# A hybrid decoder layer on eight cores: a new order for the first stages, x tiles on GpSimd's queue, weights, tables and states laid out by channel

## Chip, cores and metric

One Trainium2 chip, all eight cores, each with the same program and its own part of the batch: one prompt sequence of 2048 tokens and 16 sample sequences of 8 tokens (128 rows). The metric is the device time in microseconds of the slowest core. The engines of a core are TensorE (PE in the profile), VectorE (DVE), ScalarE (ACT), GpSimd (POOL) and SyncE (SP). Times inside the kernel are counted from the start of the profiled span.

## What is computed

One layer, bf16 matmuls and fp32 elsewhere:

```python
h = rmsnorm(x, norm1_g)
q, k, v, g, B, C, xt = split(h @ w_in)            # seven blocks of 512 columns
q, k = rotary(q), rotary(k) * 128 ** -0.5         # 4 heads of 128
o, R_new = retention(q, k, v, decay per head)     # chunks of 128 tokens, state R per head
o_ret  = silu(g) * groupnorm(o) * ret_gn_g
u = C * xt                                        # short conv over 3 tokens, per channel
o_conv = B * (w0 * u[t-2] + w1 * u[t-1] + w2 * u[t])
x = x + concat(o_ret, o_conv) @ w_out
h2 = rmsnorm(x, norm2_g)
x = x + (silu(h2 @ w_gate) * (h2 @ w_up)) @ w_down
y = rmsnorm(x, norm_f_g)
```

Outputs are y for prompt and sample, the last two rows of u (convp, convs) and the retention states (retp, rets) of both. The sample starts from given states (sconv, sret).

## The kernel before

Tokens are cut into 17 tiles of 128 rows: 16 of the prompt, in mixer groups 0 to 3 of four tiles, and the sample as tile 16, "group 4". All five engines walk through one list of stages, WORK, written by hand as text and expanded by `_work()`: each word is a letter, a group and a count (`Q0*4`: the next four Q stages of group 0), and `R1.23` is step 3 of the retention of tile 2 in group 1. Each engine does its own part of a stage, in the order of the list, and waits on semaphores for the others. A stage has no cost in the list; the order alone decides. The list is FIRST (group 0), MIDDLE (a template used for groups 1 and 2, with the sample's stages in the slots of group 1), LAST (group 3), DRAIN, then the feed-forward part. The letters:

- X: square sum of an x tile (ScalarE, `square`, L696), power for 1/rms (POOL, L1091 and L1093). Y: normalised tile hb0 (VectorE, L893); on SP the next x tile, tables and states are loaded here. P: transposes into h1T on TensorE for tiles 0 to 5 and the sample (L509), copied out by ScalarE (L738); other tiles are transposed by SP's DMA (L1217).
- K: on POOL the next load of w_in or w_out, cast from fp32 to bf16 in the DMA (L1068, L1121), in the order of LOADS: BQ and BK in two halves each, then BV, BG, BC, BX, BB, then w_out.
- q, k: first half (4 matmuls of 512 columns) of a tile's q or k projection, when only half a block has come; Q: the rest of it or a whole projection of 8; G, C: gate and conv blocks, by channel, 8 matmuls each over the group's 512 tokens (C runs through block C, X and B for each of four channel chunks in group 0: first four times C, then four times X, then four times B). G4 and C4 are the sample's, 32 matmuls of 128 columns.
- Rotations of q and k: two products on VectorE (L913, L915), difference and sum on POOL (L1135, L1136). v is copied out and scaled by ScalarE (L748).
- R, steps 0 to 4: qkT by transposes (by SP's DMA from group 1 on, L1253), scores (L596), output and state (L606 to L612) with statistics on VectorE (L852, L858) and POOL's `head_norm`, normalised copy `on` (ScalarE, L719), transposes of it and gating (VectorE, L867).
- S4: thirteen steps of the sample's retention, with J4 (POOL: memset of qm, masked values Vblk). Z4: the sample's conv state turned by TensorE (L529) into us. V: the new conv state turned by TensorE (L579), copied by VectorE and stored.
- s: filler matmuls into pS on TensorE (L534). B, N, M, H: output projection, residual, second norm, stores. F, D: feed-forward matmuls (L492, L683), E and U: final norm and stores.

TensorE writes projections into four banks (pb) in turn: a matmul group waits until the bank of the group four earlier has been emptied. SP issues its DMAs in three passes over the list: `at_once`, `soon` (4 stages later) and `later` (10 later). It stops at each wait. At R.0 of tile 4 it does this:

```python
sp.wait_ge(qk_done, max(RO[t, BQ], RO[t, BK]) + 1)
if t == 4:
    sp.wait_ge(s_full, SO[SMP] + 1)
else:
    sp.wait_ge(o_full, OO[t - 1] + 1)
sp.dma_start_transpose(out=qkT[:, :, :], in_=qk_tok[...])
```

The third to fifth x tile (tiles 2, 3 and the sample) go into xr0, xr1 and Rf0; SP loads the third at the start, the fourth after the first hb and the fifth after the second. After the fifth it waits for block BV and then loads two tiles more.

Of the kernel before, what the change touches and what calls it, by code (L numbers as in the profile page):

```python
# [9 lines left out]
ALU = mybir.AluOpType  # L10

D = 1024
# [32 lines left out]
LOADS = ((BQ, 0, 4), (BQ, 4, 8), (BK, 0, 4), (BK, 4, 8), (BV, 0, 8), (BG, 0, 8), (BC, 0, 8), (BX, 0, 8), (BB, 0, 8))  # L45
# [77 lines left out]
def _count():  # L123
# [4 lines left out]
    def b(key):  # L128
        bank[key] = len(bank)

    for st, g, k in WORK:
# [5 lines left out]
        elif st == "Z":  # L137
            b("z")
# [12 lines left out]
        elif st == "V":  # L151
            b(("v", g))
# [82 lines left out]

def build_program():
# [1170 lines left out]
```

## Time and profile before

| | |
|---|---|
| median of 3 runs | 834.2 us (834.2 to 834.44) |
| the profiled execution's own time | 835.1 us |
| its span, slowest core (core 1) | 833.5 us |
| spans of the eight cores | 830.3 to 833.5 us |
| TensorE busy | 800.2 us (96%) |
| VectorE, ScalarE, GpSimd busy | 372.5, 204.3, 180.5 us |
| DMA packets, bytes | 118090, 115.94 MB |

The span runs from the first to the last instruction of a core; 1.6 us of the execution's time lie around it. Busy time of TensorE counts its matmuls, also those that run slower for want of clock. Idle time of an engine is put down to what released it. The granted clock is 0.997 to 0.999 on all cores.

### The profile page before, as it was taken

What the parts mean: (1) busy time and instruction counts of PE and PEld (TensorE: products, weight loads), DVE (VectorE), ACT (ScalarE), POOL (GpSimd) and SP (SyncE); (2) the same over time, 40 slices, a digit from 0 to 9 for tenths busy, and PEclk for the clock granted to TensorE, in tenths of its full rate; (3) what the DMA queues carried; (4) which work ended last, traced back from release to release, by engine and by line L of the source; (5) the groups of instructions that cost most, each with busy time, mean ns of one, the idle gap of its engine ahead of it and who ended that gap; (6) DMA issues with size and microseconds to landing.
All of it is one profiled execution on the core that took longest, in us unless ns stands there. A gap on an engine that the chain in (4) does not pass through costs nothing.

```text
span 833.5 us, 13704 instructions; the slowest of 8 cores (830.3 to 833.5 us)
## 1 busy us (share of the span) xinstructions
PE 800.2 (96%) x4444; PEld 402.4 (48%) x4444; DVE 372.5 (45%) x704; ACT 204.3 (25%) x440; POOL 180.5 (22%) x291
## 2 busy tenths in 40 slices
PE   6899999899999999999999999999999999999996
PEld 2345545444444544444555554444444465564652
DVE  1635877976884687432322322222411422322323
ACT  4166234234232323121011011111211211211211
POOL 4643254545433443100110100000000100000001
PEclk9999999999999999999999999999999999999998
DMA  8999948668758879998898994650400130400301
GB/s 189 173 182 234 179 102 209 217 145 170 223 127 140 169 201 221 190 198 163 186 175 221 163 179 153 114 177 26 166 12 2 75 101 1 151 2 26 127 1 77
DMA packets 118090, 115.94 MB, mean 139 GB/s; under 512 B 45123, under 2 KB 99907, under 8 KB 118022
## 3 DMA queue, kind: packets, MB, share of 16 engines
q1 hardware_dynamic: 75158, 74.95, 34.1%
q0 software_dynamic: 37968, 26.74, 24.6%
q10 hardware_dynamic: 4896, 13.37, 4.2%
q8 instruction: 39, 0.64, 0.3%
q14 instruction: 29, 0.24, 0.1%
HBM read 95.84 MB, written 35.72 MB: 158 GB/s over the span
## 4 chain that ended last, share of the span: by engine, by line
PE 84%; DVE 4%; DMA 4%; issue 3%; POOL 2%; ACT 1%; DVEq 0%; ACTq 0%; POOLq 0%
PE pb L492 60%; PE pb L683 19%; DMA w_in<-w_in 4%; DVE Ccp L876 1%; PE pT L509 1%; POOL grstd L1105 1%; DVE hb L1033 1%; DVE u L951 1%; PE pS L534 1%; DVE Ccp L873 0%; PE pb L500 0%; PE pb L637 0%; DVE oT L867 0%; ACT junk L696 0%; PE pS L596 0%
## 5 line engine op out<-in xcount | busy, mean ns | idle before, releaser
L492 PE MATMUL pb<-h2T,gu 128*128 128x384 bf16 (+1 forms) x1760 | 326.2, 347 | 0.0
L492 PEld LDWEIGHTS pb<-h2T,gu 128*128 128x128 bf16 x1760 | 172.2, 98 | 151.8
L1039 DVE TENSOR_TENSOR aT<-pb,sgg 128x384 bf16<-128x384 f32 (+1 forms) x110 | 67.2, 611 | 229.6 <-PE pb L492 228.9
L819 ACT ACTIVATE sgg<-pb 128x384 bf16<-128x384 f32 (+1 forms) x110 | 58.6, 532 | 314.5 <-PE pb L492 311.9
L492 PE MATMUL pb<-h1T,w_in 128*128 128x512 bf16 x512 | 117.8, 379 | 3.9 <-ACT v_tok L748 1.9
L683 PE MATMUL pb<-wdnB,aT 128*128 128x512 bf16 x476 | 103.6, 379 | 0.0
L1091 POOL TENSOR_SCALAR ms<-ss 128x1 f32<-128x1 f32 x50 | 12.4, 248 | 389.9 <-ACT junk L696 389.4
L1046 DVE TENSOR_TENSOR xr<-pb,xr 128x512 f32<-128x512 f32 x68 | 47.0, 692 | 107.6 <-PE pb L683 107.6
L492 PE MATMUL pb<-w_in,h1T 128*128 128x512 bf16 x336 | 78.2, 379 | 3.8 <-ACT h1T L738 1.6
L492 PEld LDWEIGHTS pb<-h1T,w_in 128*128 128x128 bf16 x512 | 48.5, 98 | 59.6 <-issue 6.2
L683 PEld LDWEIGHTS pb<-wdnB,aT 128*128 128x128 bf16 x476 | 46.6, 98 | 55.8
L696 ACT ACTIVATE junk<-xr 128x1024 bf16<-128x1024 f32 x35 | 37.0, 1057 | 137.9 <-DVE xr L1046 92.8
L683 PE MATMUL pb<-wdnA,aT 128*128 128x512 bf16 x272 | 59.5, 379 | 0.0
L492 PE MATMUL pb<-w_out,oT 128*128 128x512 bf16 x256 | 59.0, 379 | 0.0
L492 PEld LDWEIGHTS pb<-w_in,h1T 128*128 128x128 bf16 x336 | 32.2, 98 | 42.4 <-issue 5.8
L683 PEld LDWEIGHTS pb<-wdnA,aT 128*128 128x128 bf16 x272 | 26.6, 98 | 31.8
L1135 POOL TENSOR_TENSOR qk_tok<-ra,rm 128x256 bf16<-128x256 f32 x34 | 30.3, 892 | 48.2 <-DVE rm L915 47.6
L492 PEld LDWEIGHTS pb<-w_out,oT 128*128 128x128 bf16 x256 | 24.5, 98 | 28.6 <-issue 0.7
L719 ACT ACTIVATE on<-pO,gnmr,grstd 128x128 bf16<-128x128 f32 x68 | 25.6, 460 | 41.0 <-POOL gnmr L1107 22.1
L1025 DVE TENSOR_TENSOR xr<-pb,xr 128x512 f32<-128x512 f32 x34 | 23.3, 689 | 21.8 <-PE pb L492 21.1
L913 DVE TENSOR_TENSOR ra<-pb,cs_sb 128x512 f32<-128x512 f32 x34 | 23.4, 687 | 19.2 <-PE pb L492 13.4
L1093 POOL TENSOR_TENSOR rstd<-ms,mhalf 128x1 f32<-128x1 f32 x50 | 29.2, 584 | 7.4
(122 smaller groups left out, 591.8 us busy)
## 6 DMA issues: line engine op xcount, KB each, us to landing
xr<-x_s SPq DMA_DIRECT2D x34, 512.0 KB, 6.9
xr<-x SPq DMA_DIRECT2D x19, 512.0 KB, 5.2
x_s<-xr ACTq DMA_DIRECT2D x17, 512.0 KB, 4.4
x_s<-xr SPq DMA_DIRECT2D x17, 512.0 KB, 3.6
y<-xr SPq DMA_DIRECT2D x16, 512.0 KB, 2.9
xin<-x SPq DMA_DIRECT2D x14, 512.0 KB, 5.5
gu<-w_gate POOLq DMA_DIRECT2D x11, 512.0 KB, 8.8
gu<-w_up POOLq DMA_DIRECT2D x11, 512.0 KB, 13.5
```

Of the source, the lines that this page charges most:

```text
L492: ins = pe.matmul(bk[:, 0:N], lhsT=lhsT, rhs=rhs, start=(i == 0), stop=(i == len(chunks) - 1))
L683: ins = pe.matmul(bk[:, :], lhsT=aT[:, a_slot(g, fc), s * 128:(s + 1) * 128], rhs=wd[:, fc - f0, half * 512:(half + 1) * 512], start=(fc = ...
L696: act.activation(out=junk[:, :], in_=src, func=AF.Square, scale=1.0 / 32.0, accum_out=ss[:, c:c + 1]).then_inc(sq_done[kind], 1)
L719: ins = act.activation(out=on[:, h * 128:(h + 1) * 128], in_=pO[:, h, :], func=AF.Identity, scale=grstd[:, h:h + 1], bias=gnmr[:, h:h + 1])
L819: act.activation(out=sgg[n % 2][:, 0:N], in_=bk[:, 0:N], func=AF.Silu).then_inc(free_sem(("f", g, fc, 0)), 1)
L913: dve.tensor_tensor(out=ra[i % 2][:, :].rearrange("p (h t d) -> p h t d", h=4, t=2), in0=ps4, in1=cos, op=ALU.mult)
L1025: dve.tensor_tensor(out=part, in0=bk[:, :], in1=part, op=ALU.add).then_inc(free_sem(("o", t, half)), 1)
L1039: dve.tensor_tensor(out=aT[:, a_slot(g, fc), 0:N], in0=bk[:, 0:N], in1=sgg[FO[g, fc] % 2][:, 0:N], op=ALU.mult).then_inc(free_sem(("f", g, ...
L1046: dve.tensor_tensor(out=part, in0=bk[:, :], in1=part, op=ALU.add).then_inc(free_sem(("d", g, s, half)), 1)
L1091: mark(pool.tensor_scalar(out=ms[:, c:c + 1], in0=ss[:, c:c + 1], scalar1=EPS, scalar2=None, op0=ALU.add))
L1093: pool.tensor_tensor(out=rstd[:, c:c + 1], in0=ms[:, c:c + 1], in1=mhalf[:, 0:1], op=ALU.pow).then_inc(rs_done[kind], 1)
L1135: pool.tensor_tensor(out=dst[:, :, 0, :], in0=ra4[:, :, 0, :], in1=rm4[:, :, 0, :], op=ALU.subtract)
```

## The change

- **Order.** MIDDLE is gone. FIRST, SECOND and THIRD write out the stages of groups 0 to 2 and the sample's one by one; LAST's part from `Q3 A0` on and DRAIN are the same sequence as before, cut at other places. Stage s falls from 12 to 1, and a new filler w, twice, stands at the very start (identity by identity, 512 columns, into bank 3).
- **x tiles.** LOADS holds the numbers 2, 3 and 4 behind BQ's first half; POOL loads these x tiles in its own queue at K stages, and SP no longer does.
- **Layouts.** The host puts w_in and w_out into blocks whose DMA rows are 1024 fp32 (4 KB) where they were 512; sret and rets by head and channel, rows of 8 states by 128 (4 KB) where they were 512 B; the conv states by channel, so that Z is a copy on VectorE and V only a store. Seven small tables (sig, geps, two masks, gngT, cwT, m1c) become one, `tab`.
- **End.** The last output tile's second half is done in two matmul groups of 256 columns; VectorE multiplies it by gfb ahead, ScalarE scales it by 1/rms and issues its store, while VectorE and SP do the first half.

```diff
-LOADS = ((BQ, 0, 4), (BQ, 4, 8), (BK, 0, 4), (BK, 4, 8), (BV, 0, 8), (BG, 0, 8), (BC, 0, 8), (BX, 0, 8), (BB, 0, 8))
+LOADS = ((BQ, 0, 4), 2, 3, 4, (BQ, 4, 8), (BK, 0, 4), (BK, 4, 8), (BV, 0, 8), (BG, 0, 8), (BC, 0, 8), (BX, 0, 8), (BB, 0, 8))
-FIRST = ("K0*4 Y0 X0 K0*2 Y0 P0 X0*2 Y0 s0*8 P0 s0*4 q0 P0 X0 Y0 q0*2 K0 X4 Q0*2 P0 Y4 Q0*2 k0*2 P4 k0 Q4 Q0*4 K0*3 Q0 R0.00 "
-         "Q0 R0.01 Q4 R0.02 "
-         "Q0 R0.10 Z4 Q4 G0 X1 Q0 R0.03 K0 C0 R0.11 G0 X1 Y1 R0.12 Y1 R0.20 C0 G0 P1 R0.21 G0 R0.13 X1 R0.04 C0 P1 G4 "
-         "R0.22 C0*3 X1 R0.30 Y1 R0.31 R0.14 C0 R0.23 C0*3 R0.32 C0 R0.24 P1 R0.33 Y1 C0 P1 ")
-MIDDLE = ("Xm Pm Qn*2 {0} Pm J4 Qn*2 {2} Rn.00 {1} {0} Ym {2} Xm Gn Qn Gn*2 Rn.01 Ym Bo Qn Rn.02 Bo No*2 Bo*2 Mo Rn.10 J4 "
-          "{2} S4 Rn.11 Qn Rn.03 Mo Gn Rn.12 S4 Xm Rn.20 Pm Qn Bo Ho Bo Rn.13 No Ym Rn.04 Cn Bo Qn Xm J4 Rn.14 Ho Qn Rn.21 "
-          "Mo Cn Qn No Cn Bo Rn.22 S4 Rn.30 Cn Rn.23 Mo Cn Qn Ho Rn.24 Rn.31 Cn Ym Cn J4 Ho Rn.32 Cn*3 Rn.33 S4 Cn Rn.34 Cn "
-          "Pm ")
+FIRST = ("Y0 K0 w0 K0 X0 Y0*2 K0*2 w0 K0 P0 X0 K0 X0 K0 q0 X0 K0*3 P0 s0 q0 K0 X4 Y0 P0 Q0*2 P0 q0 Q0*2 k0 Y4 k0*2 Q0*3 "
+         "K0*2 P4 Q0 Q4 R0.00 Q0 R0.01 Q4*2 R0.10 Q0 R0.02 X1 G0 Z4 Q0 Y1 G0 X1 R0.03 R0.11 Q0 P1 Y1 C0*2 R0.12 R0.20 "
+         "G0*2 R0.13 X1 R0.04 R0.21 C0*2 K0 P1 Y1 R0.22 C0*2 G4 Q1 R0.30 C0 R0.31 R0.14 C0 R0.23 X1 C0*2 R0.32 R0.33 J4 "
+         "R0.24 C0 Y1 X2 C0 Q1*2 S4 P2 R1.00 Q1*2 C4 R0.34 Y2 S4 C4 G1 Q1 P1 ")
+SECOND = ("X2 P1 Y2 R1.01 B0 G1*2 B0 N0 R1.02 M0 N0 R1.10 B0 P2 B0 C4 S4 J4 R1.03 R1.11 Q1 M0 G1 S4 R1.20 J4 R1.12 R1.04 "
+          "X2 Q1 B0 C1 Y2 N0 R1.13 P2 H0 B0 C1 Q1 B0 X2 R1.14 M0 H0 Q1*2 R1.21 B0 C1 S4 R1.30 N0 R1.22 C1 R1.23 Y2 C1 M0 "
+          "J4 Q1 P3 R1.31 C1 X3 Q2 S4 P2 R1.24 R1.32 P3 C1*2 H0 P3 C1*3 R1.33 Y3 C1 J4 Q2 X3 Q2 R1.34 G2 H0 B1 Q2 R2.00 Y3 "
+          "G2 ")
+THIRD = ("Q2 R2.01 Q2 B1 X3 R2.02 Q2 B1 N1 J4 B1 N1 S4 R2.10 M1 R2.11 G2*2 M1 Q2 R2.03 S4 R2.20 R2.12 Q2 N1 R2.13 J4 H1*2 "
+         "B1*2 R2.04 Q2 Y3 B1 C2 M1 R2.14 Q2 H1 R2.21 C2 N1 B1 C2 R2.22 S4 M1 C2 R2.30 X3 R2.23 C2 Q2 R2.24 H1 J4 C2 "
+         "R2.31 C2 Y3 R2.32 C2*3 R2.33 S4 C2 Q3 P3 C2 R2.34 G3 Q3*2 A0 S4 G3*2 Q3 B2 G3 L0 Q3 R3.00 S4 Q3 ")
...
-            text += "D%d*2 " % g + "D{0} E{0} D{0} U{0} ".format(g) * (n - 1) + "E%d " % g
-    text += "U9"
+        if g < 9:
+            text += "D%d*2 " % g + "D{0} E{0} D{0} U{0} ".format(g) * (n - 1) + "E%d " % g
+    text += "D9*3 E9 D9 U9 D9 E9 U9 D9*2 E9 U9"
...
-                    pe.wait_ge(sc_in, 16)
-                    bk, done = bank_for("z")
...
+                elif stage == "w":
+                    pe.matmul(banks[3][:, :], lhsT=identb[:, :], rhs=identb[:, :].unsqueeze(1).to_broadcast([128, 4, 128]),
+                              start=True, stop=True)
...
+                elif stage == "U" and T[k] == CLOSING:
+                    c = 2 * NT + CLOSING
+                    act.wait_ge(last_done, 2)
+                    act.wait_ge(rs_done[2], NT)
+                    act.activation(out=xr[3][:, 512:1024], in_=xr[3][:, 512:1024], func=AF.Copy,
+                                   scale=rstd[:, c:c + 1]).then_inc(last_done, 1)
+                    act.wait_ge(last_done, 3)
+                    act.dma_start(out=y_d[CLOSING * 128:(CLOSING + 1) * 128, 512:1024], in_=xr[3][:, 512:1024]).then_inc(y_out[3], 16)
...
+                    dve.wait_ge(sc_in, 16)
+                    dve.wait_ge(tab_in, 16)
+                    settle()
+                    mark(dve.tensor_copy(out=us[:, :, 0:2], in_=convT[:, :, :].rearrange("p c (b j) -> p (c b) j", j=2)))
...
+                    if g == 9 and s == 2 and half:
+                        drained(dve, ("d", g, s, half))
+                        dve.tensor_tensor(out=xr[3][:, c], in0=part, in1=gfb[:, c], op=ALU.mult).then_inc(last_done, 1)
...
             def load_w_in(blk, c0, c1):
-                pool.dma_start(out=w_in[blk][:, c0:c1, :],
-                               in_=w_in_d[c0 * 128:c1 * 128, blk * 512:(blk + 1) * 512].rearrange("(kc p) n -> p kc n", p=128)
+                pool.dma_start(out=w_in[blk][:, c0:c1, :].rearrange("p (q c) n -> p q (c n)", c=2),
+                               in_=w_in_d[blk, c0 // 2:c1 // 2].rearrange("q p n -> p q n")
                                ).then_inc(half_in[blk] if c1 < 8 else w_in_in[blk], 16)
+            def load_x(i):
+                dst, arrived, _ = x_buf(i)
+                t = BY_X[i]
+                pool.dma_start(out=dst, in_=x_d[t * 128:(t + 1) * 128, :]).then_inc(arrived, 16)
...
                 elif stage == "K" and k < len(LOADS):
-                    load_w_in(*LOADS[k])
+                    if isinstance(LOADS[k], int):
+                        load_x(LOADS[k])
+                    else:
+                        load_w_in(*LOADS[k])
...
                     if i == 0:
-                        load_x(3)
                         load_cs(0)
                     elif i == 1:
-                        load_x(4)
                         load_cs(2)
                         sp.wait_ge(w_in_in[BQ], 16)
-                        for dst, src in ((sig[:, :, :], sig_d), (geps[:, :, :], geps_d)):
-                            sp.dma_start(out=dst, in_=src).then_inc(decay_in, 16)
...
+                        sp.dma_start(out=tab[:, :], in_=tab_d).then_inc(tab_in, 16)
+                        sp.dma_start(out=convT[:, :, :], in_=sc_d).then_inc(sc_in, 16)
...
-                sp.dma_start(out=Rf[it % 2][:, :, :], in_=sr_d[b0:b0 + HB, h, :, :].rearrange("b d v -> d b v")
+                sp.dma_start(out=Rf[it % 2][:, :, :], in_=sr_d[h, it % 2]).then_inc(rf_in[it % 2], 16)
...
                 elif stage == "V":
-                    drained(sp, ("v", g))
+                    sp.wait_ge(convT_done, 1 if g == 4 else 2)
```

## Rows read from the trace of the kernel before

**Rows 1.** The page, busy time: share of the span and instructions of TensorE.
```profile
PE 800.2 (96%) x4444; PEld 402.4 (48%) x4444; DVE 372.5 (45%) x704; ACT 204.3 (25%) x440; POOL 180.5 (22%) x291
```

**Rows 2.** Busy time by stretch: from:to, length, each engine's busy us, PEclk, DMA share, GB/s.
```profile
0.00:12.30 12.30, 4.76 (x12) 1.96 (x13) 1.51 (x2) 4.77 (x8) 6.26 (x14) 1.00 0.75 174
12.30:56.70 44.40, 38.30 (x208) 17.91 (x208) 20.23 (x34) 18.14 (x39) 25.38 (x39) 1.00 1.12 189
56.70:113.80 57.10, 52.01 (x388) 29.28 (x389) 39.28 (x98) 25.55 (x54) 18.59 (x31) 1.00 0.99 183
113.80:188.80 75.00, 72.01 (x465) 35.73 (x464) 61.14 (x125) 26.64 (x69) 36.63 (x52) 1.00 0.68 175
188.80:263.80 75.00, 72.02 (x448) 35.35 (x447) 56.24 (x125) 25.36 (x64) 31.83 (x49) 1.00 0.76 172
...
825.40:833.50 8.10, 0.05 (x1) 0.00 (x0) 3.30 (x4) 0.72 (x2) 0.84 (x2) 0.71 0.34 130
```

**Rows 3.** Chain that ended last: start us, length, what.
```profile
22.29 34.22 DMA w_in<-w_in
...
277.23 0.99 PE pb L579 x8
```

**Rows 4.** DMA queue 0 in 50 to 60 and in 330 to 340 us: packets, MB, share.
```profile
q0 software_dynamic: 1468, 1.48, 110.6%
...
q0 software_dynamic: 2345, 1.18, 109.2%
```

**Rows 5.** Queue 1 in 20 to 30 us; issues with time to landing (10 to 20 us), timeline.
```profile
q1 hardware_dynamic: 1002, 0.83, 35.7%
...
w_in<-w_in POOLq DMA_DIRECT2D x1, 1024.0 KB, 39.7
xr<-x SPq DMA_DIRECT2D x1, 512.0 KB, 8.0
...
8.46 1.85 POOL L1068 DMA_DIRECT2D w_in<-w_in  x2
...
39.50 0.95 SPq L1193 DMA_DIRECT2D xin<-x  x2
```

**Rows 6.** Timeline of the start: start us, length, instruction, [idle before <- releaser].
```profile
12.31 3.57 PE L534 MATMUL pS<-h1T,identb 128*128 128x512 bf16 x8 [1.27 <-ACT h1T L738]
...
16.67 1.03 PE L534 MATMUL pS<-h1T,identb 128*128 128x512 bf16 x4
16.93 1.02 ACT L738 ACTIVATE h1T<-pT 128x1024 bf16<-128x1024 bf16 x1 [2.49 <-PE pT L509]
17.54 1.03 PE L541 MATMUL pb<-w_in,h1T 128*128 128x512 bf16 x4
...
24.05 0.61 PE L509 MATMUL pT<-identb,hb 128*128 128x128 bf16 x8 [0.94 <-DVE hb L893]
...
56.75 1.89 PE L492 MATMUL pb<-h1T,w_in 128*128 128x512 bf16 x8 [1.49 <-DMA w_in<-w_in]
```

**Rows 7.** Timeline of TensorE, groups 0 and 1; then landing times of qkT's DMAs.
```profile
79.75 0.38 PE L596 MATMUL pS<-qkT 128*128 128x128 bf16 x4 [1.37 <-ACT qkT L772]
...
93.13 3.61 PE L492 MATMUL pb<-w_in,h1T 128*128 128x512 bf16 x16 [1.36 <-DVE oT L971]
...
106.94 1.89 PE L492 MATMUL pb<-h1T,w_in 128*128 128x512 bf16 x8 [1.88 <-ACT v_tok L748]
...
162.04 0.38 PE L509 MATMUL pT<-identb,on 128*128 128x128 bf16 x4 [1.70 <-ACT on L719]
...
DMA to landing us min/median/max: 3.1/3.4/6.5
```

**Rows 8.** Timeline of the tail.
```profile
825.62 0.69 DVE L1046 TENSOR_TENSOR xr<-pb,xr 128x512 f32<-128x512 f32 x1 [2.33 <-PE pb L683]
...
826.41 0.63 ACT L829 ACTIVATE junk<-xr 128x512 bf16<-128x512 f32 x1 [2.19 <-DVE xr L1046]
...
828.37 1.42 DVE L1053 SCALAR_TENSOR_TENSOR xr<-xr,rstd,gfb_sb 128x512 f32<-128x512 f32 x2 [0.86 <-POOL rstd L1165]
```

More of the change, by code:

```diff
@@ L1 @@
+import itertools
 import numpy as np
@@ L114, in dstep, with dcols @@
 def dstep(g, k):
+    if g == 9 and k == 6:
+        return 2, 2
     return (k % 4, k // 4) if g == 0 else (k // 2, k % 2)
+def dcols(g, s, part):
+    if g == 9 and s == 2:
+        return (slice(0, 512), slice(512, 768), slice(768, 1024))[part]
+    return slice(part * 512, (part + 1) * 512)
 def ffn_range(g):
@@ L573, in tensor_program @@
                               [(w_in[blk][:, kc, cc * 128:(cc + 1) * 128], h1(g)[:, kc, :]) for kc in range(8)], N)
-                elif stage == "V":
-                    nr = 32 if g == 4 else 2
-                    bk, done = bank_for(("v", g))
-                    pe.wait_ge(convT_done, 1 if g == 4 else 2)
-                    for cc in range(4):
-                        ins = pe.matmul(bk[0:nr, cc * 128:(cc + 1) * 128], lhsT=convT[:, cc, 0:nr], rhs=identf[:, :],
-                                        start=True, stop=True)
-                    ins.then_inc(done, 1)
                 elif stage == "R":
@@ L676, in tensor_program @@
                     wd = wdnA if g < 5 else wdnB
+                    part = dcols(g, s, half)
                     if g in (0, 5):
@@ L682, in tensor_program @@
                             drained(pe, ("f", g, max(fc, f1 - 3), 1))
-                        ins = pe.matmul(bk[:, :], lhsT=aT[:, a_slot(g, fc), s * 128:(s + 1) * 128],
-                                        rhs=wd[:, fc - f0, half * 512:(half + 1) * 512], start=(fc == f0), stop=(fc == f1 - 1))
+                        ins = pe.matmul(bk[:, 0:part.stop - part.start], lhsT=aT[:, a_slot(g, fc), s * 128:(s + 1) * 128],
+                                        rhs=wd[:, fc - f0, part], start=(fc == f0), stop=(fc == f1 - 1))
                     ins.then_inc(done, 1)
@@ L824, in scalar_program @@
                         act.wait_ge(*prior.pop())
-                        for half in range(2):
+                        for half in range(3):
                             drained(act, ("d", g, k, half))
-                            part = slice(half * 512, (half + 1) * 512)
-                            c = 2 * NT + t if half == 0 else 3 * NT
+                            part = dcols(g, k, half)
+                            c = 2 * NT + t if half == 0 else 3 * NT + half - 1
                             act.activation(out=junk[:, part], in_=xr[k][:, part], func=AF.Square, scale=1.0 / 32.0,
@@ L1044, in vector_program @@
                     dve.wait_ge(xb_in[s], 16 * IO[g, s])
-                    part = xr[s][:, half * 512:(half + 1) * 512]
-                    dve.tensor_tensor(out=part, in0=bk[:, :], in1=part, op=ALU.add).then_inc(free_sem(("d", g, s, half)), 1)
+                    c = dcols(g, s, half)
+                    part = xr[s][:, c]
+                    dve.tensor_tensor(out=part, in0=bk[:, 0:c.stop - c.start], in1=part, op=ALU.add
+                                      ).then_inc(free_sem(("d", g, s, half)), 1)
+                    if g == 9 and s == 2 and half:
+                        drained(dve, ("d", g, s, half))
+                        dve.tensor_tensor(out=xr[3][:, c], in0=part, in1=gfb[:, c], op=ALU.mult).then_inc(last_done, 1)
                 elif stage == "U":
@@ L1051, in vector_program @@
                     c = 2 * NT + t
-                    for part in (slice(0, 512), slice(512, 1024)) if t == CLOSING else (slice(0, 1024),):
-                        dve.scalar_tensor_tensor(out=xr[k][:, part], in0=xr[k][:, part], scalar=rstd[:, c:c + 1],
-                                                 in1=gfb[:, part], op0=ALU.mult, op1=ALU.mult).then_inc(y_done, 1)
+                    part = slice(0, 1024)
+                    if t == CLOSING:
+                        part = slice(0, 512)
+                    dve.scalar_tensor_tensor(out=xr[k][:, part], in0=xr[k][:, part], scalar=rstd[:, c:c + 1],
+                                             in1=gfb[:, part], op0=ALU.mult, op1=ALU.mult).then_inc(y_done, 1)
         def gpsimd_program(pool):
@@ L1348, in sync_program @@
             for s in range(4):
[L1349 removed]
+                sp.wait_ge(y_out[s], 16 * (sum(s < len(T) for T in FFN) + int(s == 3)))
             for q in (cvp_out, cvs_out, rp_out):
```

149 lines of the change are left out of this document (56 added, 93 removed).

## Prediction, made before the changed kernel was run

> **What bounds the kernel now.** The page comes first: TensorE is busy 800.2 of 833.5 us [rows 1], so only two things can move the time: TensorE work taken out, and its 33.3 us of idle time. The table of stretches says where that idle time lies (length less TensorE's busy time) [rows 2]: 7.5 us in the first 12.3, then 6.1 up to 56.7 us, 5.1 in the rest of the first group, 3.0 in group 1, 3.0 in group 2, and 8.05 after the last matmul. That leaves 0.6 us for the 561 us between 263.8 and 825.4, where nothing can be won but by taking out matmuls.
>
> The chain of waits names the owner of the start: one 34.2 us piece of DMA, the load of w_in's block C, issued at 22.29 us and landed at 56.5, ahead of TensorE's first work on it at 56.75 [rows 3]. The 16 DMA engines are full all the while: their mean share in 12.3 to 56.7 us is 1.12 [rows 2]. Landings: block V by 39.5 us, when SP passes its wait on it and issues the next x tiles; block G 39.7 us after its issue (about 9.4 us, the second of the pair at 8.46), so 49.1; block C 56.5 [rows 3 to 5].
>
> TensorE's own timeline gives the start's other half. The twelve matmuls of stage s are filler, 4.4 us. The first eight go at 446 ns for 512 columns, which is the 1.2 GHz level, though the granted clock is 1.00; the last four at 215 ns, the 2.4 GHz level, after 4.4 us of nearly unbroken work. First real projection at 17.54 us, fourth tile transposed at 24.05 after a wait of 0.94 for its hb, first C at 56.75 [rows 6].
>
> The stalls of groups 0 to 2 each have a name [rows 7]: 1.37 us for qkT (R0.30 and R0.31 stand with no TensorE work between them), 1.36 for a bank that VectorE empties late, 1.88 for v_tok (ScalarE waits for qm's memset, which POOL does after four rotations), and in group 1 1.70 for on, in front of R1.24; the other 1.3 of group 1's 3.0 are three short waits behind VectorE at the sample's state products, just before. Group 2 repeats all four of them 75.0 us later.
>
> **The change, part by part.**
>
> **1. Rows of 4 KB for w_in.** A block was 1024 packets of 2 KB read, 1 KB written; it becomes 512 of twice the size. With the queue full, 1468 such packets moved in 10 us, 109 ns each on one of 16 engines; packets of half the size moved 2345 in 10 us, 68 ns [rows 4]. So 41 ns for the second KB and 27 fixed: 4 KB would take 191 ns, a block 6.1 us where it takes 7.0. Bounds: nothing gained, if the bytes set the pace; 3.5 us a block, if a packet took its 109 ns whatever its size. I take 0.9, the straight line through the two rows. The saving has accumulated to 2.6 us at V, 3.5 at G, 4.4 at C.
>
> **2. One table for seven small ones, and states by channel.** The 1002 packets of the hardware queue in 20 to 30 us took 35.7% of 16 times 10 us, 57 us [rows 5]. About 870 of them are the tables' (128 rows each), some 40 ns apiece: 35 us, 2.2 on each engine. The new pair is 256 packets, about 1.0. Gain 1.2 us, in front of V. The retention states' rows grow from 512 B to 4 KB; they are read and written beside TensorE work, and no stall of TensorE names them [rows 7]: nothing.
> Together V lands at 35.7, G at 44.4, C at 50.9.
>
> **3. Third to fifth x tile on POOL.** The same bytes. SP issued the fourth tile only after the first hb, and it was normalised late: its hb was ready for the transposes at 24.05. Now x tile 3 goes out early and tiles 4 and 5 after the first power, at about 9 us, ahead of BQ's second half, which needs some 13 us of DMA time in front of it and lands near 18. ScalarE now squares the fourth tile at about 14.5 before it copies the second, so its hb follows the third's at once and it is transposed near 20.3 instead of 24.05. What is queued behind POOL's powers is now the loads: the second half of BQ behind the first power (8.5 us), BK's halves behind the second and third (about 14 and 16 us), V behind the fourth (18). The DMA engines still hold work then: up to 17 or 18 us for the bytes issued by 11. So nothing lost, while that cover lasts; without it each us POOL is late is a us on every block.
> The Trainium skill's page "DMA: Bandwidth & Descriptors" (Issuing engines are not separate DMA queues) says that transfers of every issuer share the same 16 engines, so the move itself buys no bandwidth. The fourth tile, issued on SP beside four queued halves of w_in, landed in 8.0 us, where w_in's blocks took over 30; that agrees with sharing [rows 5]. By the same page (Queues, rings and completion order) an engine alternates between queues, so SP's tile passed the weights and POOL's must stand in line; the sum would be the same, since here only BQ's first half, 3 us, stands ahead of it.
>
> **4. TensorE from the second tile to the first C.** It starts when h1T of tile 2 is there, 17.95 us [rows 6]. Up to the new list's first C there are 133 matmuls of 512 columns (28.7 us at 215.5 ns), six transposes of 0.45 and 0.9 of retention: 32.3. Only two fillers stand early, so the work starts at the 1.2 GHz level; if TensorE is as long at it from here as the old one was from 12.3 us, 4.4 us, 2.2 us are lost. One more, an estimate, for short waits for rotations and copies such as make up much of the 6.1 us there. First C at 53.5 us; V (needed at 37) and G (needed at 45 to 46) are in. The old kernel was at 56.75 there and had still to do a G, a transpose and R0.11's scores, 2.4 us: 59.1. **Gain 5.6 us.** With part 1 worth nothing, G lands at 47.9, the work after it is 7.6, and the gain is 3.6.
>
> **5. The new order of groups 0 to 2.** A C now stands between R0.30 and R0.31 (1.7 us over 1.37). J's memset stands ahead of the sample's transposes and group 1's rotations (1.88 gone). The X blocks of the conv, four VectorE passes each, are spread by a G4 and a Q. Of 5.1 us I leave 1.5: −3.6. Group 1 has 9.6 us of TensorE work between R1.22 and R1.24 where it had 6.2, which covers the 1.70; of 3.0 I leave 1.3: −1.7. Group 2 keeps 6.2 there and loses one rotation ahead: −0.7. New: R1.00 makes SP wait for the sample's scores, and between these and R1.01 stand 5.3 us instead of 8.7; the transposing DMA takes 3.4 from issue to landing, 6.5 at worst [rows 7], and h1T's DMAs queue behind it on SP. R1.30 has 5.2 instead of 6.2. Bounds 0 and 4 us; I take +1.0, as the cover is larger than the median and smaller than the worst. **Gain 5.0 us**, bounds 0 and 8.5.
>
> **6. Matmuls taken out.** The first V stage, 0.99 us, is a link of the chain itself [rows 3]; the second has as many matmuls of the same kind and lies in a full stretch. **Gain 1.95.** Z (1.0) is inside part 4.
>
> **7. The tail.** The last add and square of 512 columns, 0.69 and 0.63, become 256 wide, about 0.42 each: −0.5. After rstd the two scalings in a row, 1.42 together, become one on VectorE beside one on ScalarE, and the second store goes out about 0.6 earlier [rows 8]. The extra add on POOL and VectorE's multiplications by gfb lie under the last 1.5 us of matmuls; uncovered they would be 0.4. Halving matmuls costs 0.1. **Gain 1.0 us**, bounds 0.3 and 1.5.
>
> Sum: 5.6 + 5.0 + 1.95 + 1.0 = 13.5 from the profiled execution's 835.1 gives 821.6; the median, 834.2, is 0.9 below that execution: **820.7 us**.
>
> **The rivals.**
> *Bytes, not packets, pace w_in.* For: the engines are full either way. Against: halved packets moved only 1.6 times as many. Part 4 gives 3.6: 822.7 us.
> *The stalls only move.* VectorE is busy 61.1 of 75 us in group 1 [rows 2] and has as much to do as before; a list that is smoother in one place is tighter in another, and every SP wait stands in a longer line. Part 5 is worth 0: 825.7 us.
> *All of it pays.* w_in any faster adds nothing to part 4, which TensorE then bounds (6.6 if its waits vanish), part 5 worth 8.5, the tail 1.5: 820.7 − 1.0 − 3.5 − 0.5 = 815.7, and 813 if the 1.2 GHz level lasts no longer than the first tile.
> *TensorE stays at 1.2 GHz (the slower side).* Ten fillers that ran it up before the first projection are gone, and the work up to 20 us has gaps (h1T of the first and second tile). A us at the lower level costs 0.5. The 13.5 us and the 1.7 to the slower bound are eaten up if the lower level lasts some 30 us longer than my 22.4, to 53 us, that is, all through the phase fed by DMA: about 836 to 840. Against: before, TensorE was at the upper level 4.4 us after it began to work, and kept it over the idle 0.94 at 24 us [rows 6]; from 18 us on the new list has no longer gap than that.
>
> **How the numbers follow.** A difference under 0.2% (1.7 us) is what a measurement here can hardly tell from none. Chances: forecast 0.50, bytes 0.15, stalls move 0.17, all pays 0.10, TensorE slow 0.05, others in between 0.03. The range reaches from the low case to past the stalls: 813 to 828. The forecast's own is 818 to 823.5. Faster by over 0.2%: 0.92; within: 0.03; slower: 0.05.
>
> **What would show it.** w_in's C issued and landed near 51 us; SP's x tiles after V near 36; 512-column matmuls at 216 ns from about 22 us; first C on TensorE near 53; in groups 0 to 2 about 5 to 6 us idle instead of 11; no matmul on convT; the time from the last matmul to the end near 7 us instead of 8.05. Wrong, if w_in packets take over 109 ns a 2 KB, if POOL's loads leave the DMA engines empty between 12 and 20 us, if pS waits for qkT at R1.01, or if the cause of the old stalls was VectorE's total work and not its order.

## The result

The changed kernel takes 831.32 us (median of five runs) beside 834.73 of the kernel before (six): ratio 0.9953, interval [0.994, 0.9966]. That is a gain of 3.4 us, where 13.5 were forecast, and outside the range. Runs in which one die had a visibly lower granted clock, 861 to 985 us long whatever the kernel, are left out of every median, mean and ratio of this document; with the one of 974.84 us the median here would be 831.45. The profiled execution of the changed kernel has 831.57 us, the slowest core, core 2, a span of 830.0.

The page, and the stretches of core 2, against [rows 1, 2]:
```profile
PE 802.1 (97%) x4425; PEld 404.5 (49%) x4425; DVE 370.7 (45%) x704; ACT 206.0 (25%) x443; POOL 181.0 (22%) x295
```
```profile
12.30:56.70 44.40, 40.47 (x198) 19.32 (x199) 21.73 (x36) 17.48 (x36) 27.53 (x42) 0.94 1.07 197
56.70:113.80 57.10, 56.19 (x420) 31.78 (x419) 41.06 (x102) 27.45 (x62) 19.73 (x33) 1.00 0.82 181
113.80:188.80 75.00, 69.21 (x430) 33.89 (x428) 56.30 (x120) 25.31 (x65) 33.90 (x49) 0.95 0.69 180
188.80:263.80 75.00, 72.23 (x450) 35.41 (x449) 57.58 (x126) 26.15 (x64) 33.32 (x51) 1.00 0.63 161
```
TensorE's idle time (length less busy) in the rest of group 0 fell from 5.1 us to 0.9, by somewhat more than the forecast 3.6. In group 1 it rose from 3.0 to 5.8. And PEclk, the granted clock, is 0.94 and 0.95 in two stretches where it was 1.00: 19 recorded matmuls fewer take 1.9 us more in all.

The chain of waits of core 2 names the new links, against [rows 3] (start, length):
```profile
9.20 12.81 DMA w_in<-w_in
...
113.86 8.87 DMA qkT<-qk_tok
...
139.20 7.15 DMA xr<-x
```
The 34.2 us of block C are gone. In their place stand the second half of block BQ, which lands at 22.0 us, and in group 1 two transfers that were never on the chain: a transposing DMA of q and k, and the reload of a residual.

TensorE's timeline of the start, core 2, against [rows 6]:
```profile
15.65 1.01 PE L509 MATMUL pT<-identb,hb 128*128 128x128 bf16 x8 [1.44 <-DVE hb L890]
...
18.53 1.86 PE L537 MATMUL pb<-w_in,h1T 128*128 128x512 bf16 x4 [1.45 <-ACT h1T L727]
20.19 1.06 PE L509 MATMUL pT<-identb,hb 128*128 128x128 bf16 x8
22.25 3.57 PE L549 MATMUL pb<-w_in,h1T 128*128 128x512 bf16 x8 [1.00 <-DMA w_in<-w_in]
25.61 1.06 PE L509 MATMUL pT<-identb,hb 128*128 128x128 bf16 x8
...
35.72 2.27 PE L492 MATMUL pb<-w_in,h1T 128*128 128x512 bf16 x8
...
57.81 0.38 PE L492 MATMUL pb<-h1T,w_in 128*128 128x512 bf16 x1
```
Eight matmuls in 3.57 us are the 1.2 GHz level; eight in 1.89 would be the 2.4 GHz level. From 22.25 us to the first C at 57.81 there is no wait at all: blocks V, G and C are always in. At 35.72 eight take 2.27 us; the granted clock is 0.82 in 35 to 50 us, on all four cores of this die and on none of the other, so that first C is late on this core for that reason too (54.6 on the mean of the cores in the kernel after measured again, without such a stretch).

TensorE's waits in groups 0 and 1, against [rows 7], core 2; then the landing times of qkT's DMAs over the execution:
```profile
100.31 0.38 PE L509 MATMUL pT<-identb,on 128*128 128x128 bf16 x4 [0.91 <-ACT qk_tok L776]
122.97 0.58 PE L584 MATMUL pS<-qkT 128*128 128x128 bf16 x4 [2.62 <-DMA qkT<-qk_tok]
150.70 0.64 PE L625 MATMUL pb<-Rf,qm 128*32 128x128 f32 x16 [1.10 <-DVE rm L911]
151.90 0.38 PE L492 MATMUL pb<-Vblk,qk_tok 128*128 128x512 bf16 x1 [0.55 <-DVE rm L911]
153.09 0.58 PE L492 MATMUL pb<-Vblk,qk_tok 128*128 128x512 bf16 x1 [0.82 <-DVE xr L1014]
```
```profile
DMA to landing us min/median/max: 2.7/4.1/8.9
```
All of the old waits of group 0 are gone, with one of 0.91 new. The first of group 1 is R1.11, waiting for a transpose; all eight cores have it, 1.2 to 2.6 us. The three about 151 us have one cause, which VectorE's timeline and SyncE's tell:
```profile
146.44 0.69 DVE L1014 TENSOR_TENSOR xr<-pb,xr 128x512 f32<-128x512 f32 x1 [4.40 <-DMA xr<-x]
```
```profile
122.87 0.33 SPq L1203 DMA_DIRECT2D xr<-x  x1
123.35 0.65 SPq L1295 DMA_DIRECT2D rets<-Rf  x1
137.81 1.24 SPq L1252 DMA_TRANSPOSE qkT<-qk_tok  x1
139.20 0.72 SPq L1203 DMA_DIRECT2D xr<-x  x1
```
SyncE waits up to 137.8 us for the q and k of tile 2 (stage R1.20), and the next residual's reload stands behind that wait. VectorE idles 4.40 us for it, and TensorE behind VectorE.

The tail, against [rows 8]: the last add and square are 256 wide, and two scalings run side by side.
```profile
823.32 0.42 DVE L1036 TENSOR_TENSOR xr<-pb,xr 128x256 f32<-128x256 f32 x1 [0.31 <-PE pb L672]
...
825.49 0.72 ACT L827 ACTIVATE xr<-xr,rstd 128x512 f32<-128x512 f32 x1 [1.14 <-POOL rstd L1171]
825.50 0.75 DVE L1049 SCALAR_TENSOR_TENSOR xr<-xr,rstd,gfb_sb 128x512 f32<-128x512 f32 x1 [1.22 <-POOL rstd L1171]
```

### The profile page after: what moved, and what is told of

Read it like the earlier page. It is cut to its first block, busy times and chain, and to the rows that moved or that the text cites. A ratio compares the mean times of both kernels' runs of the same rounds, so it can differ in the third digit from the quotient of the medians.

```text
span 830.0 us, 13653 instructions; the slowest of 8 cores (825.6 to 830.0 us)
## 1 busy us (share of the span) xinstructions
PE 802.1 (97%) x4425; PEld 404.5 (49%) x4425; DVE 370.7 (45%) x704; ACT 206.0 (25%) x443; POOL 181.0 (22%) x295
## 3 DMA queue, kind: packets, MB, share of 16 engines
HBM read 95.84 MB, written 35.72 MB: 159 GB/s over the span
## 4 chain that ended last, share of the span: by engine, by line
PE 86%; DMA 4%; DVE 3%; issue 3%; POOL 2%; ACT 1%; ACTq 0%; DVEq 0%; SPq 0%; POOLq 0%
PE pb L492 61%; PE pb L672 19%; DMA w_in<-w_in 2%; DMA qkT<-qk_tok 1%; DMA xr<-x 1%; PE pb L549 1%; PE pT L509 1%; DVE oT L864 0%; DVE Ccp L873 0%; PE pb L500 0%; POOL qk_tok L1138 0%; PE pO L594 0%; PE pb L537 0%; DVE rm L911 0%; POOL grstd L1106 0%
## 5 line engine op out<-in xcount | busy, mean ns | idle before, releaser
L672 PE MATMUL pb<-wdnB,aT 128*128 128x512 bf16 (+1 forms) x490 | 103.6, 373 | 0.0
L1092 POOL TENSOR_SCALAR ms<-ss 128x1 f32<-128x1 f32 x50 | 14.1, 282 | 374.6 <-ACT junk L685 373.7
L1036 DVE TENSOR_TENSOR xr<-pb,xr 128x512 f32<-128x512 f32 (+1 forms) x69 | 47.2, 684 | 105.6 <-PE pb L672 105.6
L492 PE MATMUL pb<-w_in,h1T 128*128 128x512 bf16 x336 | 80.7, 387 | 0.0
L1138 POOL TENSOR_TENSOR qk_tok<-ra,rm 128x256 bf16<-128x256 f32 x34 | 28.3, 833 | 71.9 <-DVE rm L911 71.9
L1014 DVE TENSOR_TENSOR xr<-pb,xr 128x512 f32<-128x512 f32 x34 | 23.2, 687 | 25.8 <-PE pb L492 20.1
```

The lines of the kernel that those rows point to most:

```text
L492: ins = pe.matmul(bk[:, 0:N], lhsT=lhsT, rhs=rhs, start=(i == 0), stop=(i == len(chunks) - 1))
L672: ins = pe.matmul(bk[:, 0:part.stop - part.start], lhsT=aT[:, a_slot(g, fc), s * 128:(s + 1) * 128], rhs=wd[:, fc - f0, part], start=(fc = ...
L1014: dve.tensor_tensor(out=part, in0=bk[:, :], in1=part, op=ALU.add).then_inc(free_sem(("o", t, half)), 1)
L1036: dve.tensor_tensor(out=part, in0=bk[:, 0:c.stop - c.start], in1=part, op=ALU.add).then_inc(free_sem(("d", g, s, half)), 1)
L1092: mark(pool.tensor_scalar(out=ms[:, c:c + 1], in0=ss[:, c:c + 1], scalar1=EPS, scalar2=None, op0=ALU.add))
L1138: pool.tensor_tensor(out=dst[:, :, 0, :], in0=ra4[:, :, 0, :], in1=rm4[:, :, 0, :], op=ALU.subtract)
```

## A ledger by stretch

Each core passes the same marks: its first w_out matmul (first B stage), its first w_gate matmul (first F), its first matmul of the last pass (D9), its end. Gains against the kernel before, in us, are means over the eight cores of one profiled execution each. The new list does 1.73 us of TensorE work (one stage of eight matmuls, net) after the first B instead of before it; the two first columns are corrected for that. "Forecast" puts the terms of the sum in the stretches: parts 4 and 5's group 0; part 5's groups 1 and 2 with the first V; the second V; part 7.

| | to first B | B to F | F to D9 | tail | mean of cores |
|---|---|---|---|---|---|
| forecast | 9.2 | 2.4 | 1.0 | 1.0 | 13.6 |
| after | 5.5 | -2.9 | 1.1 | 0.9 | 4.5 |
| after, measured again | 7.5 | -2.0 | 1.1 | 0.9 | 7.4 |
| order mended | 7.0 | 2.8 | 1.1 | 0.8 | 11.7 |
| order and start mended | 9.1 | 2.2 | 1.1 | 0.8 | 13.3 |
| order and start mended, fillers | 9.5 | 1.9 | 1.1 | 0.8 | 13.4 |

The rows are one execution each. Of the 2.0 us between the two measurements of the kernel after, up to the first B, 1.6 are lost clock: four cores at 0.82 for 15 us, and a dip on a fifth. The mean span fell from 831.7 to 827.3, but the time is the slowest core's. Over the timed runs the slowest core is 1.5 us above the mean of the eight before, and 2.8 after: another 1.3 us of the miss (0.9 measured again).

## The experiments

Experiments 2 to 5 and 6 to 9 were timed in two sets of rounds on one chip, experiments 1 and 10 to 12 in a third set on another. The kernel before, timed beside each set, took 834.31, 834.57 and 834.32 us. The kernel after was not timed on the chip of experiments 2 to 9, so the ratios to the kernel before, with their intervals, are what carries over from set to set.

**1. The kernel after, again, with the last three.** No edit.

> The kernel after, unchanged, on the same chip as the experiments, to separate what an edit does from what differs between chips and executions. Theory (the edits did it): 830.5 to 832 us, the mean span over the cores 826 to 827 us, as in its first measurement (831.4; 826.7). Rival (a part of the gain of the edited kernels is the chip's): under 830 us, with a mean span near 825, and every earlier difference shrinks by as much.

828.78 us, 0.9932 [0.9919, 0.9945], mean span 824.9. The rival holds in size: 2.5 us of what separates the first measurement from the edited kernels is not the edit's. That it is the chip's is not shown: this run was made on the chip of experiments 10 to 12 alone, and the kernel before hardly differs, 834.73 and 834.32 us. In this profile no core has a granted clock below 1.00 in 35 to 50 us, while four had 0.82 in the first: 15 us at 0.82 are 2.7 us. Not every run of the first measurement had that stretch, though: in the one of 830.48 us core 0 has a mean clock of 0.998, and such a stretch alone would leave 0.997. What brings it on, and what else separates the two measurements, stayed open. Edited kernels are compared with both from here on.

**2. More fillers at the start.**
```
-... X0 K0*3 P0 s0 q0 K0 X4 Y0 P0 Q0*2 ...
+... X0 K0*3 s0*4 P0 s0*4 q0 K0 X4 Y0 P0 s0*4 Q0*2 ...
```


> The changed kernel with eleven more filler matmuls of stage s in the gaps of its start (four ahead of the second tile's transposes, three more behind them, four ahead of the first full projections). Theory A (clock): TensorE stays at its lower level until 26 to 28 us only because it works with gaps; with the fillers the projections run at 216 ns from about 18 us, the first C comes about 3 us earlier (52.5 instead of 55.8 on a core without dips), and the dips of the granted clock at 35 to 50 us, seen on die 0, go away or move: ratio to the kernel before 0.990 to 0.992, against 0.9953 of the changed kernel. Theory B (arrival): the second half of block q lands at 22.3 us and everything after it waits for data; the fillers win at most 1 us, first C at 55 or later, ratio 0.994 to 0.996. Dips unchanged: they come from DMA or from the load of the whole die.

828.07 us, 0.9929 [0.9915, 0.9943]: no difference from the kernel after measured again. On seven cores TensorE is at the 2.4 GHz level by 16 to 19 us, but these then wait 1.0 to 2.8 us for BQ's second half, and the four that wait longest (2.0 us and more) fall back. Fillers alone buy nothing that can be measured while that half is late.

**3. The residual's reload.**
```
-... M0 G1 S4 R1.20 J4 R1.12 R1.04 ...
+... M0 G1 S4 J4 R1.12 R1.20 R1.04 ...
```


> The changed kernel with one word of SECOND moved: R1.20 behind R1.12, so that SP issues the reload of a residual x tile (line 1203) before it waits for R1.12's output. Theory A (a queue's order): in the changed kernel that reload is issued at 134.6 us though it was free from about 120, VectorE waits 4.5 us for it and TensorE then stalls 2.6 us at the sample's state products near 146 us; with the word moved the reload goes out near 121 us, VectorE's wait and those stalls vanish, 2 to 3 us: ratio 0.992 to 0.993. Theory B (VectorE's total work is the bound of group 1): the stalls appear a few us later in other places and the ratio stays at 0.995.

827.28 us, 0.991 [0.9895, 0.9926]: clear of the first measurement of the kernel after (0.9953), not of the second (0.9932). The reload goes out at 122.7 us instead of 134.6 (core 5), and the three waits at 146 to 151 us are gone on all cores, which shows their cause. But 4 to 6 us on, a wait of 2.09 us for qkT appears (152.09; 1.7 to 3.0 on the eight cores), at the next transpose that SyncE issues late.

**4. The old order with the new layouts and tail.** FIRST, MIDDLE and LAST as before, x tiles on SyncE; V stages empty.

> The old list of stages, the old fillers and the x tiles on SP, with all of the change's layouts (w_in, w_out, tables, states by channel, no Z and V on TensorE) and its tail. Theory A (layouts bring the time, the order brings little): two V stages and Z 3.0 us, tail 0.7, w_in's blocks landing 3 to 4 us earlier: 828 to 830 us, ratio 0.992 to 0.995, as good as the changed kernel or better, and no dips of the granted clock. Theory B (the order was needed to use the earlier blocks): the start is bound by the chain of tiles, only the removed matmuls and the tail count: 831.5 us, ratio 0.996.

832.71 us, 0.9985 [0.9974, 0.9995]. The mean span over the timed runs is 2.4 us under the one before. Z (1.0), the V stages (1.95) and the tail (0.6 in this profile) would account for 3.5: in the old order the 4 KB rows, the one table and the states by channel, taken together, are worth nothing in time, though V lands at 36.3 us, 1.9 earlier. Of the first V's 0.99 nothing is seen here either: B to F is 0.2 us longer.

**5. w_in in 2 KB rows.**
```
-    w_in_d = din("w_in", [7, 4, 128, 1024])
+    w_in_d = din("w_in", [D, INC])
```


> The changed kernel with w_in's DMA rows at 2 KB again, all else as changed. Theory A (packets pace the weights): block V lands about 2.6 us later than in the changed kernel (36.2), block C 4.4 us later, first C on TensorE 2 to 3 us later, ratio 0.998 to 0.999. Theory B (bytes pace them, or TensorE bounds the start): landings within 1 us of the changed kernel's and ratio 0.995 to 0.996.

829.58 us, 0.9943 [0.993, 0.9957]: between the two measurements of the kernel after. DMA queue 0 in 20 to 30 us, core 2, after and then with 2 KB rows (packets, MB, share):
```profile
q0 software_dynamic: 746, 1.45, 90.3%
```
```profile
q0 software_dynamic: 1450, 1.45, 101.0%
```
A 4 KB packet takes 0.903 x 160 / 746 us = 194 ns; 191 was forecast from [rows 4]. Two of 2 KB take 223. The bytes in these 10 us are the same 1.45 MB, but over the whole start the blocks did come sooner. The loads of V, G, C and X, core 2, after and then with 2 KB rows (count, size, median from issue to landing):
```profile
w_in<-w_in POOLq DMA_DIRECT2D x4, 1024.0 KB, 27.4
```
```profile
w_in<-w_in POOLq DMA_DIRECT2D x4, 1024.0 KB, 31.0
```
On the mean of the cores V lands at 36.6 us with 4 KB rows and at 37.4 with 2 KB, G at 44.4 and 47.0, C at 52.2 and 53.5, X at 59.4 and 63.7; four profiled runs with 4 KB rows agree within 0.6 us at V, G and C, and within 1.0 at X. So on the landings theory A has the direction, with a third of its size at V and C; on the time theory B holds. With 2 KB rows TensorE waits for V or G on three cores, 1.0 us at most; with 4 KB it waits for neither.

**6. Two state steps later.** On top of experiment 3.
```
-... R1.03 R1.11 Q1 M0 ...      -... Q1*2 R1.21 B0 C1 S4 ...
+... R1.03 Q1 R1.11 M0 ...      +... Q1*2 B0 C1 R1.21 S4 ...
```


> The kernel after with the residual reload behind R1.12 (as in the run before, 827.5 us) and, besides, the two state steps that waited there for their transposed q and k moved one or two stages later: R1.11 behind a Q stage, R1.21 behind one B and one C stage. Theory (the stalls of the new order are waits for the transposing DMA, and a stage of 1.7 us ahead of each covers it): the waits of 1.6 us (R1.11, up to 3.4 on another core) and 2.1 us (R1.21) shrink to under 0.5 each, no other wait of over 0.5 us comes in their place up to 165 us, and the time is 1.5 to 3 us under that run's, 824.5 to 826 us. Rival (the stalls only move): a wait of the same size turns up within the next ten stages, and the time stays at 827 to 828 us.

825.8 us (three runs), 0.989 [0.9873, 0.9907], clear of both measurements of the kernel after. R1.11's wait is gone on all eight cores, and so are the clock dips at 120 to 130 us. The other stands, 2.38 us at 153.76 (core 5): I had named the wrong step. Between it and the scores of R1.21 at 143.2 lie R1.22 and R1.23; it is R1.31, whose transpose goes out at 146.5 behind R1.22.

**7. BQ's second half ahead of the sample's x tile.** On top of experiment 2.
```
-LOADS = ((BQ, 0, 4), 2, 3, 4, (BQ, 4, 8), ...      -... q0 K0 X4 Y0 P0 s0*4 ...
+LOADS = ((BQ, 0, 4), 2, 3, (BQ, 4, 8), 4, ...      +... q0 K0 Y0 P0 X4 s0*4 ...
```


> The kernel after with the extra warm-up matmuls (as in the first run, 828.1 us), and the second half of w_in's first block ahead of the sample's x tile on GpSimd's queue, with the sample's norm two stages later. Theory (the x tiles ahead of that half hold TensorE up at the start): the half lands near 20.5 to 21 us instead of 22.2, the wait of 1 to 2.3 us at the second q pass shrinks by the same, more cores keep the full granted clock between 20 and 30 us, and the time is 1 to 2 us under that run's, 826 to 827 us. Rival (the later blocks, not this half, set when group 0 begins): V and G land where they did, the gained time is waited for at the first V or G stage, and the time stays at 828 us within 0.5.

827.39 us, 0.9911 [0.9897, 0.9924]. SyncE passes its wait on that half at 20.4 us (mean over the cores) instead of 22.7, and the first G starts at 45.6 instead of 47.0; the mean first B is 1.4 us earlier. The end gained 0.8 only: B to F is longer by 0.6, with more clock lost in the unmended group 1 (1.3 us against 0.6, mean of the cores). Theory right on the landing; the time lies between the two and is not clear of experiment 2's (0.9929).

**8. x tiles back on SyncE's queue.**

```
-LOADS = ((BQ, 0, 4), 2, 3, 4, (BQ, 4, 8), ...      (on SyncE)  i == 0: +load_x(3)
+LOADS = ((BQ, 0, 4), (BQ, 4, 8), ...                           i == 1: +load_x(4)
```
SyncE also issues load_x(2) at the start again, and three of the K stages are gone.


> The kernel after with one part undone: the third, fourth and fifth x tiles are issued by SyncE again, from where the kernel before issued them, and GpSimd's queue holds w_in alone. Theory (that move cost about 3 us of the second half's landing, and half of it reaches the end): the half lands at 18 to 19 us instead of 22 to 23, the first V and G stages start 1 to 2 us earlier, and the time is 829.5 to 830.5 us against 831.4. Rival 1 (the w_in blocks set the start whatever is ahead): 831 to 832 us. Rival 2 (x tiles on SyncE's queue come late for the norms, and the transposes behind them too): slower than the kernel after, 832.5 us or more.

832.56 us, 0.9973 [0.9964, 0.9982], slower than the kernel after by 1.2 us (the intervals touch) and 3.8 us: rival 2. The half lands at 19.3 us, but the norms' tiles come late. Core 2's timeline of TensorE:
```profile
13.95 1.87 PE L537 MATMUL pb<-w_in,h1T 128*128 128x512 bf16 x4 [3.25 <-DMA w_in<-w_in]
20.46 1.86 PE L537 MATMUL pb<-w_in,h1T 128*128 128x512 bf16 x4 [3.32 <-ACT h1T L727]
28.02 0.61 PE L509 MATMUL pT<-identb,hb 128*128 128x128 bf16 x8 [3.04 <-ACT h1T L727]
```
So the move to GpSimd pays 1.2 to 3.8 us with this order, and costs 3.3 us at BQ's second half: issued at 9.0 us behind three tiles it lands at 22.6, at 8.5 behind two at 20.4, at 7.8 behind none at 19.3. The first half comes 1.7 us sooner by it (12.1 for 13.8). The Trainium skill's page "DMA: Bandwidth & Descriptors" (Two DMAs through the same engine are not ordered) says that within one queue of an engine descriptors start in order; the trace agrees.

**9. Experiments 2 and 3 together.**

> The kernel after with the extra warm-up matmuls and the residual reload behind R1.12, the edits that alone gave 828.1 and 827.5 us. Theory (two separate losses): they add, 831.4 less 3.4 less 3.9, so 824 to 825 us. Rival (both only take clock dips off the slowest core, and the next slowest core then sets the time): 826.5 to 827.5 us.

826.54 us, 0.9918 [0.9892, 0.9944]; the four runs are 825.23, 826.31, 826.78 and 832.07. They do not add: the time is the rival's. The mean span is 821.9, no better than experiment 3's 822.4 by what the runs can tell, and the slowest core stands 4.2 us above it.

**10. The order mended.** After, with experiment 3's edit, R1.11 behind Q1, and R1.31 behind one more C.
```
-... J4 Q1 P3 R1.31 C1 X3 ...
+... J4 Q1 P3 C1 R1.31 X3 ...
```


> The kernel after with the new order's three faults mended and nothing else: the residual reload behind R1.12 (R1.20 one place later), R1.11 behind a Q stage, and R1.31 behind one more C stage; the wait of 2 us at 150 to 154 us stands at R1.31, not at R1.21 as I had put it before. Theory (the order's gain was real and was lost to one reload and two transposing DMAs): TensorE's idle time in 113.8 to 188.8 us falls from 5.5 us in the kernel after to under 2, and the time is 824 to 825.5 us. Rival (stalls only move): another wait of over 1 us for qkT, on or oT turns up in that stretch, and the time stays at the 826.5 to 827.5 us of the runs that mended one or two of them.

823.24 us (three runs), 0.9872 [0.9856, 0.9888], 5.5 us under the kernel after in the same rounds. Core 3, its slowest:
```profile
113.80:188.80 75.00, 73.27 (x471) 35.97 (x470) 61.68 (x126) 27.94 (x71) 38.49 (x56) 1.00 0.78 187
```
```profile
120.21 0.38 PE L584 MATMUL pS<-qkT 128*128 128x128 bf16 x4 [1.00 <-DMA qkT<-qk_tok]
152.88 0.38 PE L584 MATMUL pS<-qkT 128*128 128x128 bf16 x4 [0.31 <-DMA qkT<-qk_tok]
```
At 152.88 stands R1.31. On core 3 the mend covers its transpose, on cores 1 and 4 not wholly (1.44 and 1.20 us):
```profile
153.38 0.38 PE L584 MATMUL pS<-qkT 128*128 128x128 bf16 x4 [1.44 <-DMA qkT<-qk_tok]
```
Mean idle time in that stretch is 1.3 us, where it was 5.5 and 5.2 in the two measurements of the kernel after and 3.2 before; no core has over 1.8. And the clock dips there are gone: of 16 cells (8 cores, 120 to 130 and 145 to 160 us) six were below 0.97 after, five when measured again, none here, nor in experiments 11 and 12. The theory holds on idle time and time; the rival's sign, a wait of over 1 us for qkT, is there on two cores, without its price.

**11. Order and start mended.** Experiment 10 with 7's edits, without fillers.

> The run with the mended order, and besides the second half of w_in's first block ahead of the sample's x tile on GpSimd's queue, without extra warm-up matmuls. Theory (the start's loss is that half's late landing): the first G stage starts 1 to 2 us earlier than in the mended order alone, and the time is 822.5 to 824 us. Rival (a start gained is given back as a lower granted clock or as waits behind it): the same time as the mended order alone, within 0.5 us.

823.29 us (three runs), 0.9858 [0.9842, 0.9874]. First G at 45.3 us instead of 47.5, the mean span 1.6 us less; but the median time is the same, and the ratio's gain lies within the intervals.

**12. The same with fillers.**

> The run before with 12 extra warm-up matmuls in the gaps of the start. Theory (TensorE at the lower level until 27 us costs a part of the start): the first G stage starts near 45.5 us, 0.5 to 1 us earlier than without them, and the time is 822 to 823.5 us, the fastest of all. Rival (group 0 then waits for V and G instead): no difference from the run without them.

These are eleven more, as in experiment 2.

821.7 us, 0.9848 [0.9834, 0.9862]: the lowest median, 7.1 us under the kernel after of the same rounds and 12.6 under the kernel before, but not clear of experiment 11: the mean span is 0.3 us less, the first G 0.4 us earlier. Its start, core 5:
```profile
18.02 1.02 PE L537 MATMUL pb<-w_in,h1T 128*128 128x512 bf16 x4 [0.70 <-ACT h1T L727]
...
20.70 1.89 PE L549 MATMUL pb<-w_in,h1T 128*128 128x512 bf16 x8 [0.34 <-ACT h1T L727]
```
The second half no longer holds it, and eight matmuls take 1.89 us, not 3.57. All cores' first G lies between 44.5 and 45.4 us, where the kernel after had 46.7 to 50.9. What holds TensorE next is the second half of BK: near 30 us all eight cores wait for it, 0.3 to 1.4 us, where two did in experiment 11.

## Why the prediction was wrong

Of the 10.1 us that were missed, 5.3 lie between first B and first F, 3.7 ahead of first B, and 1.3 in the spread of the cores (ledger; the tail and the second V came out).

**Part 5 failed**, "I take +1.0" and group 1's "−1.7": B to F fell 5.3 us short (4.4 measured again). For group 0 it was right (mean idle time 5.15 to 1.00, forecast −3.6); in group 2 idle time fell by 0.2 where 0.7 was forecast. Group 1 was to end 0.7 us better and was 2.3 worse in idle time, with clock dips on top. I priced R1.00/R1.01 and R1.30/R1.31 at +1.0. R1.01 was harmless. R1.31 waited 0.8 us at most in the kernel after, and 1.7 to 3.0 once the stall ahead of it was gone (experiment 3). R1.11, which I had not looked at, waited 1.2 to 2.6 us. And a third item was missing altogether: I followed TensorE's cover but not SyncE's queue, where R1.20 now stood ahead of a residual's reload: 2.5 us of TensorE's time on core 2. Experiment 10 mends the three and finds B to F 2.8 us better, where 2.4 was forecast. So the rival "The stalls only move" described the kernel as it was written, but not a law: the waits came from three places in the list, and VectorE, which that rival blamed, does as much work in the mended one (61.7 us of 75, before 61.1).

**Parts 3 and 4 failed**, "ahead of BQ's second half, which ... lands near 18" and "Nothing lost". It landed at 22.0 on core 2: issued at 9.2, near the forecast 8.5, it took 12.8 us more, where the forecast leaves 9.5. The kernel before had it at 20.3 on the mean, with no x tile ahead of it in its queue, and no row stood behind a landing 2 us sooner than that with three tiles ahead. Since the list puts this projection ahead of it, TensorE's fourth tile was transposed at 25.61 instead of 20.3. TensorE stayed at 1.2 GHz till about 27 us (core 2), where 22.4 was forecast. Together: start and group 0 gained 5.5 (7.5 measured again) of 9.2. With the half one tile earlier they gained 9.1 (experiment 11), with fillers too 9.5 (experiment 12), and the mean first C came at 52.9 and 52.5 us; so the sum of part 4 was sound and its start time was not. That TensorE bounds the start from there, with V, G and C always in, was right; first C at 57.8 (54.6 measured again, mean of the cores) instead of 53.5.

**Part 1's** price of a packet was right to 2% (194 ns against 191), and its use too large: against 2 KB rows V came 0.8 us sooner where 2.6 were forecast, C 1.3 where 4.4, X 4.3 (experiment 5). Neither the straight line nor the rival "Bytes, not packets" describes that. In time the rows are worth nothing that experiments 4 and 5 can tell, as TensorE had become the bound; the 2.0 us by which part 4 falls "with part 1 worth nothing" is not seen.

**Part 2**: SyncE passes V at 36.7 us on the mean of the cores, 38.2 before: 1.5 us sooner (2.2 measured again) where 3.8 were forecast. No run undoes the one table or the states' layout alone, so their share is not shown. **Part 6** was right for the second V (1.07); the first is not seen by itself. **Part 7**: 0.9 of 1.0.

**Not in the sum at all**: the spread of the cores, 1.3 us, and the granted clock. The slow rival asked whether the 1.2 GHz level lasts long at the start; what came were the 15 us at 0.82 in the profiled execution and, in group 1, dips on single cores at waits of 1.7 to 2.8 us for R1.11 or behind the reload's waits, 2.5 to 3.1 us together. The dips in group 1 come and go with the waits (experiment 10), on other cores in each execution, and in the kernel after the slowest of the eight had one in both profiles. Not every such wait brings one: in the first measurement core 0 had both, 1.93 and 3.0 us, and no dip.

## What to carry to other kernels

When an order written by hand is changed, walk every queue that follows it, not only the engine that is to be kept busy: for each wait of SyncE or GpSimd, list what is issued behind it and when that is needed. Price a transfer by what stands ahead of it in its own queue and by when it was issued, and hold the result against its landing in the kernel before. And with eight cores the slowest counts: a wait that costs 2 us on average, and sometimes a clock dip behind it, costs the maximum over the cores.

## What the runs showed of the hardware

- A transposing DMA of 128 rows took 2.7 us at least, 4.1 at the median and 8.9 at worst from issue to landing, with a core's DMA engines 63 to 69% busy in groups 1 and 2; 3.1, 3.4 and 6.5 in the kernel before, with 68 to 76%. What makes it slower is not shown.
- Doubling a casting load's rows from 2 to 4 KB cut that queue's busy share from 101% to 90% in 10 us in which both moved 1.45 MB; over the start the 1024 KB blocks V, G, C and X landed 0.8 to 4.3 us sooner.
- In the kernel after, measured again, the cores wait at the same place of the start, and go on at different levels: these four reach it with transposes at the lower level (1.06 us for eight), then after 1.51 and 1.91 us of waiting, cores 0 and 7 take 1.89 us for eight matmuls (2.4 GHz); after 1.39 and 1.53 us, cores 1 and 4 take 3.57 (1.2 GHz).
- In one execution the four cores of a die had a granted clock of 0.82 for 15 us of unbroken matmuls, at the same time, and the other die 1.00. The Trainium skill's page "TensorE: Matmul & The Clock Gate" (Seeing it yourself) names a limit on a die's current that takes all of its cores to 13/16 of 2.4 GHz, 0.8125, and holds that while the load lasts. Level and extent agree; but here the clock was back at 1.00 after 15 us, with TensorE at work without a wait, and no run here shows its cause.
